# Adding a bias row with two short matmuls instead of loading it by DMA and adding it on VectorE

**Profile.** How to read it: one execution, slowest core, us unless ns; L and a number is a source line. 1 busy time by engine, 2 the same in 40 slices (tenths; PEclk the granted TensorE clock), 3 DMA queues, 4 the chain that set the end, 5 groups by cost and what they waited for, 6 DMA issues and landing times.

```text
span 2192.8 us, 23012 instructions
## 1 busy us (share of the span) xinstructions
PE 2035.9 (93%) x9027; PEld 1377.7 (63%) x9027; DVE 943.8 (43%) x1986; ACT 491.1 (22%) x784; POOL 166.5 (8%) x209
## 2 busy tenths in 40 slices
PE   5999999999999987999679999999999999789993
PEld 2787776667777773444248787666776678544441
DVE  1135027667756862111242531476676138511115
ACT  1241113433410010111133410134343000111112
POOL 2000000000000002000340000000000000200004
PEclk8999999999999988999889999999999999799997
DMA  9761012332264337999751111132323430689974
GB/s 346 245 217 46 30 48 83 119 110 93 69 211 144 134 116 292 363 356 359 259 167 58 59 36 39 37 128 93 110 87 106 144 125 29 245 308 366 358 284 162
DMA packets 172697, 360.92 MB, mean 165 GB/s; under 512 B 11536, under 2 KB 124816, under 8 KB 161648
## 3 DMA queue, kind: packets, MB, share of 16 engines
q1 hardware_dynamic: 145808, 269.43, 35.4%
q0 software_dynamic: 19408, 64.70, 8.2%
q10 hardware_dynamic: 7376, 25.33, 2.8%
HBM read 303.52 MB, written 58.52 MB: 165 GB/s over the span
## 4 chain that ended last, share of the span: by engine, by line
PE 79%; DMA 10%; DVE 6%; issue 1%; POOL 1%; ACT 1%; SPq 1%; ACTq 0%; DVEq 0%; POOLq 0%
PE PS L932 75%; DMA ring<-in_expert_w_up_dram 6%; PE PS L936 4%; DMA const<-in_const_dram 1%; DMA mg<-rows 1%; DVE ar L1535 1%; POOL rows L908 1%; DVE xr L665 1%; DMA xr<-out_y_dram 1%; DMA rows<-br,posi 1%; DMA br<-rows,posi 1%; DVE xr L538 1%; PE PS L632 1%; DVE st L667 0%; DVE ar L663 0%
## 5 line engine op out<-in xcount | busy, mean ns | idle before, releaser
L932 PE MATMUL PS<-hT,ring 128*128 128x320 f32 (+1 forms) x2624 | 716.8, 436 | 3.1 <-DVE vec L1588 1.6
L932 PEld LDWEIGHTS PS<-hT,ring 128*128 128x128 f32 (+1 forms) x2624 | 486.3, 188 | 209.8 <-issue 6.7
L932 PE MATMUL PS<-ring,mg 128*128 128x512 f32 (+1 forms) x1552 | 553.0, 511 | 22.8 <-DMA ring<-in_expert_w_up_dram 9.1
L932 PEld LDWEIGHTS PS<-ring,mg 128*128 128x128 f32 x1552 | 290.8, 192 | 232.0 <-issue 202.1
L538 DVE SCALAR_TENSOR_TENSOR xr<-ring,cs,xr 128x256 f32<-128x256 f32 x560 | 246.7, 482 | 10.0
L932 PE MATMUL PS<-br,ring 128*128 128x320 f32 x768 | 215.6, 434 | 0.8 <-DVE br L1732 0.8
L932 PEld LDWEIGHTS PS<-br,ring 128*128 128x128 f32 x768 | 145.1, 190 | 64.2 <-issue 4.2
L1330 ACT ACTIVATE xr<-PS 128x256 f32<-128x256 f32 (+1 forms) x108 | 56.0, 524 | 554.0 <-PE PS L932 553.9
L932 PE MATMUL PS<-ring,hT 128*128 128x256 f32 x800 | 177.4, 381 | 1.7 <-DVE ar L1535 1.7
L1535 DVE TENSOR_TENSOR mg<-PS,mg 128x256 f32<-128x256 f32 x38 | 16.1, 425 | 377.2 <-ACT mg L1330 365.5
L932 PEld LDWEIGHTS PS<-ring,hT 128*128 128x128 f32 x800 | 150.5, 190 | 26.3 <-issue 5.5
(11 more groups left out here) (216 smaller groups left out, 1509.5 us busy)
## 6 DMA issues: line engine op xcount, KB each, us to landing
ring<-in_w_in_dram SPq DMA_DIRECT2D x50, 1024.0 KB, 7.9
ring<-in_ada_w_dram SPq DMA_DIRECT2D x46, 1024.0 KB, 5.2
ring<-in_expert_w_gate_dram SPq DMA_DIRECT2D x38, 1024.0 KB, 8.5
ring<-in_expert_w_up_dram SPq DMA_DIRECT2D x38, 1024.0 KB, 10.7
ring<-in_expert_w_down_dram SPq DMA_DIRECT2D x38, 1024.0 KB, 5.3
rows<-br ACTq DMA_DIRECT2D x38, 512.0 KB, 9.1
mg<-rows SPq DMA_DIRECT2D x36, 512.0 KB, 11.4
rows<-const POOLq DMA_DIRECT2D x1, 13824.0 KB, 52.4
```

The costliest lines, as they stand in the source:

```text
L932: return nc.tensor.matmul(out, lhsT, rhs, start=start, stop=stop, skip_group_check=True)
```

**Starting point.**

| | us |
|---|---|
| median of 3 runs | 2197.26 |
| lowest, highest | 2194.65, 2205.29 |
| the profiled execution's own time | 2194.65 |
| its span in the profile | 2192.8 |
| TensorE (PE) busy | 2035.9 (93%) |
| TensorE weight loads (PEld) busy | 1377.7 (63%) |
| VectorE (DVE) busy | 943.8 (43%) |
| ScalarE (ACT) busy | 491.1 (22%) |
| GpSimd (POOL) busy | 166.5 (8%) |
| mean DMA rate | 165 GB/s |

**Task.**

```python
def trunk_layer(x, cond, lp, alpha, ctx):
    mod = (jax.nn.silu(cond) @ lp["ada_w"] + lp["ada_b"])[:, None, :]
    sh_a, sc_a, gt_a, sh_m, sc_m, gt_m = jnp.split(mod, 6, axis=-1)
    h = x * (1 + sc_a) + sh_a
    ...
    gates = jax.nn.sigmoid(mg).reshape(B, L, N_BRANCH, D_MODEL)
    y = jnp.sum(gates * proj, axis=2) @ lp["w_out"]
    x = layer_norm(alpha * x + gt_a * y, lp["ln1_g"], lp["ln1_b"])
    h2 = x * (1 + sc_m) + sh_m
    y2 = hier_moe(h2, ...)
    x = layer_norm(alpha * x + gt_m * y2, lp["ln2_g"], lp["ln2_b"])
```

**Change tried.** For blocks 8 to 23 the bias no longer goes through `staged`. The bias already lies in SBUF, as 48 rows of 128 in `vst` (rows 32 to 79). Two more matmuls per block accumulate it into the same PSUM rows: the weights are one column of the identity, broadcast to two columns (80 x 2), and the moving tile is `vst[0:80, :]` (80 x 128), once for each 128 columns. The 16 bias loads per layer and the waits tied to them go, the semaphore is renamed, and VectorE's move becomes a copy (or an add of 1.0 for the four scale blocks). VectorE waits only for the store of two blocks before.

```diff
@@ GpSimd's queue
-                def bias_load(b):
-
-                    pool.dma_start(staged[b % 2], A["ada_b"][l, 256 * b:256 * (b + 1)].partition_broadcast(2)).then_inc(on.mod_staged[b % 2], 16)
-
-                pool.wait_ge(on.states_in, 4)
-                for b in range(MOD_FIRST, MOD_FIRST + 2):
-                    bias_load(b)
                 for b in range(MOD_FIRST, MOD_ALL):
                     on.wait_moved(pool, ("mod", b))
-                    pool.dma_start(mod_rows[b // 4 - 2, :, 256 * (b % 4):256 * (b % 4 + 1)], staged[b % 2]).then_inc(on.mod_staged[b % 2], 16)
-                    if b + 2 < MOD_ALL:
-                        pool.wait_ge(on.mod_staged[b % 2], 16 * (2 * ((b - MOD_FIRST) // 2) + 2))
-                        bias_load(b + 2)
-                for staged_rows in on.mod_staged:
-                    pool.wait_ge(staged_rows, 16 * (MOD_ALL - MOD_FIRST))
+                    pool.dma_start(mod_rows[b // 4 - 2, :, 256 * (b % 4):256 * (b % 4 + 1)], staged[b % 2]).then_inc(on.mod_stored[b % 2], 16)
+                for stored in on.mod_stored:
+                    pool.wait_ge(stored, 16 * (MOD_ALL - MOD_FIRST) // 2)
@@ TensorE
                         for c in range(2):
-                            last = mm(ps[0:2, 0:256], cst("pick")[:, c:c + 2], acc[b % 2][:, 256 * c:256 * (c + 1)], c == 0, c == 1)
+                            mm(ps[0:2, 0:256], cst("pick")[:, c:c + 2], acc[b % 2][:, 256 * c:256 * (c + 1)], c == 0, False)
+                        for ct in range(2):
+                            r = V_ADA + 2 * b + ct
+                            last = mm(ps[0:2, P * ct:P * (ct + 1)], ident[0:V_NORM, r:r + 1].to_broadcast([V_NORM, 2]), vst[0:V_NORM, :], False, ct == 1)
                     last.then_inc(on.filled, 1)
@@ VectorE
-                    dve.wait_ge(on.mod_staged[b % 2], 16 * (2 * ((b - MOD_FIRST) // 2) + 1))
+                    if b >= MOD_FIRST + 2:
+                        dve.wait_ge(on.mod_stored[b % 2], 16 * ((b - MOD_FIRST) // 2))
                     if b // 4 - 2 == 2:
-                        moved(V.scalar_tensor_tensor(out=staged[b % 2], in0=ps[0:2, 0:256], scalar=1.0, in1=staged[b % 2], op0=ALU.add, op1=ALU.add))
+                        moved(V.tensor_scalar(staged[b % 2], ps[0:2, 0:256], 1.0, None, ALU.add))
                     else:
-                        moved(tt(staged[b % 2], ps[0:2, 0:256], staged[b % 2], ALU.add))
+                        moved(V.tensor_copy(staged[b % 2], ps[0:2, 0:256]))
```

More of the change, by code:

```diff
@@ L452, in __init__ @@
                 self.y_stored = [sem(f"y_stored{i}") for i in range(2)]
-                self.mod_staged, self.mod_rows_in = [sem(f"mod_staged{i}") for i in range(2)], sem("mod_rows_in")
+                self.mod_stored, self.mod_rows_in = [sem(f"mod_stored{i}") for i in range(2)], sem("mod_rows_in")
                 self.experts_done, self.h2_stored = sem("experts_done"), sem("h2_stored")
```

**Forecast.** The prediction took TensorE to bound the stage; removed loads counted nothing, and 128 added instructions cost 16.4 to 17.7 us, perhaps a little less. So 2197 + 16 = 2213 us, between 2205 and 2221.

**After the run.** New time over old: 1.0069, so slower.

The changed kernel is slower. Its median is 2214.37 us over 7 runs, against 2202.14 us over 7 runs of the kernel before; the medians are 12.2 us apart. The ratio, an estimate over the runs and not the quotient of these two medians, is 1.0069, with a 95% interval of 1.0046 to 1.0093, which is +15 us (+10 to +20). All 16 recorded executions of the changed kernel took from 2207.12 to 2225.83 us, and no recorded one of the kernel before took longer than 2205.76 us. The two profiled executions have spans of 2192.8 and 2205.3 us, 12.5 us apart.

What follows compares the result with a forecast made beforehand.

Steps and rivals of the forecast that it cites:

- TensorE bounds the stage: Stage of the change, both layers: TensorE busy for all of a 100 us window, VectorE 69 us, ScalarE 37 to 41 us.
- The removed loads are worth nothing: GpSimd's queue waited 47.6 us for its stores before the next bias load; no row shows VectorE waiting; counted as nothing.
- Nothing gives the time back later: Behind the stage: the rest of the layer begins when the merge ends, and shifts by as much.
- The price of one instruction: Added bias matmuls on TensorE: 128 instructions at 0.128 to 0.138 us each, 16.4 to 17.7 us in all.
- The rival of overlapping light matmuls: Added matmuls overlap at 0.069 us each, costing 8.8 us, time 2206 us; chance of within 0.5% was 0.22.

**Why the prediction was right, and where its sum was too high.**

The forecast was 2213 us, between 2205 and 2221, with a chance of 0.75 for slower by over 0.5%. The median measured was 2214.37 us; the ratio of 1.0069 lies beyond 0.5%, though the low end of its interval, 1.0046, does not. That forecast and median are 1 us apart is in part luck: the forecast started from 2197 us and added 16, while the median of the kernel before, over more runs, was 2202.14 us and the stages grew by 13.6 us.

**The cause.** The change made the kernel slower by 15 us (ratio 1.0069, interval 1.0046 to 1.0093) because it put 64 float32 matmuls, 128 instructions, on TensorE in the two stages where TensorE is what everything waits for. Added to the kernel before with nothing removed, these matmuls alone gave the ratio 1.0070 (1.0045 to 1.0095); the changed kernel without them gave 0.9995 (0.9981 to 1.0010). In the traces each of the two stages, from its first selector matmul to VectorE's last product of the merge, grew by 6.8 us, 13.6 us together.

**TensorE bounds the stage: right.** The forecast read this from windows with TensorE busy for 100 of 100 us at a granted clock of 1.00, and from 0.4 us of its waiting for VectorE over 340 us (the same view has a second such row, also of 0.4 us, which changes nothing). Issuing the bias matmuls twice lengthened the stages by 13.8 and 13.7 us, twice the 6.8: every added instruction counts in full where there is no slack.

**The removed loads are worth nothing: right.** The forecast saw GpSimd's queue waiting 47.6 us for its stores, but nobody waiting for that queue. With the matmuls in place, the stages took 399.0 and 392.8 us with the bias loads, their waits and the old VectorE operation kept, and 398.9 and 392.8 us without them. So 32 DMA loads with their waits were taken out, and the path did not get shorter.

**Nothing gives the time back later: right.** From the first merge's end to the second stage it took 687.0 us before and 687.4 us after, and from the second merge's end to the end of the span 395.3 and 393.8 us.

**The price of one instruction: too high.** The sum took 0.128 to 0.138 us for an instruction with 128 moving columns, from the busy time of neighbouring groups divided by their counts, and came to 16.4 to 17.7 us, used as 16. The stages show 6.8 / 64 = 0.106 us, and 13.8 / 128 = 0.108 us where the bias matmuls were issued twice; that is 0.107 us, or 13.6 us in all. The measured ratio, +15 us with an interval of +10 to +20, holds both; the lengths of the stages decide. The error is in the reading of the busy row. TensorE's timeline before shows one block (start, duration of the run of instructions):

```profile
345.05 4.47 PE L932 MATMUL PS<-br,ring 128*128 128x320 f32 x16
349.44 1.02 PE L932 MATMUL PS<-xr,const 128*2 128x256 f32 x4
350.40 0.44 PE L932 MATMUL PS<-ar 128*64 128x128 f32 x4
```

and after:

```profile
349.79 1.02 PE L922 MATMUL PS<-xr,const 128*2 128x256 f32 x4
350.65 0.60 PE L922 MATMUL PS<-vst,const 80*2 80x128 f32 x4
351.19 0.44 PE L922 MATMUL PS<-ar 128*64 128x128 f32 x4
```

Before, 0.96 us pass from the selector's start to the start of the next work; after, with the bias matmuls behind it, the selector hands over after 0.86 us, that is 0.215 us for each of its four instructions of 256 columns. The trace before could have told this spacing. Cut to 350.35 to 350.45 us, its timeline shows the last of the four selector instructions, three spacings behind the first, (350.09 - 349.44) / 3 = 0.217 us, and the first two of the next job:

```profile
350.09 0.38 PE L932 MATMUL PS<-xr,const 128*2 128x256 f32 x1
350.40 0.33 PE L932 MATMUL PS<-ar 128*64 128x128 f32 x2
```

The other 0.10 us is an edge, paid once at the handover to the next job. Before, it stood behind the selector; after, it moved behind the bias group, which belongs to the same job: 351.19 - 350.65 = 0.54 us for four instructions at 0.107 and the same edge. The block grew by 0.44 us, close to the 0.43 us of the columns alone. The edge is not special to two-column weights. The 16 instructions with 128-column weights and 320 moving columns ahead of the selector have it too: at the selector's rate they take 0.269 us each, an estimate, and from their start to the selector's 349.44 - 345.05 = 4.39 us passed, 0.09 more than 16 x 0.269. What makes the edge was not tested. The selector's busy time of 1.02 us in this block holds the edge of 0.10 us and 0.06 us in which it overlaps what follows. Halving its busy share of 0.256 us charged half of both to new instructions that add neither. The new group's own busy time, 19.3 us, misleads in the same way; issued twice, the group shows 33.2 us, and the second half costs 13.9 us.

```profile
L922 PE MATMUL PS<-vst,const 80*2 80x128 f32 x256 | 33.2, 272 | 0.0
```

The Trainium skill, "Perfetto Trace Analysis", section "Identifying the Most-Contended Engine", says that matmul busy time is no good measure of how close a kernel is to roofline, because pipelined instructions look smaller in the trace. This case agrees that busy time misleads, but here it misled upward: a busy share per instruction was 20 to 40% above what an added instruction cost (0.128 and 0.151 against 0.107 us). The same page, section "Engine Utilization", gives the array an output rate of 307.2 G elements/s, halved for FP32_LOW_HIGH. If each of the two instructions of a float32 matmul passes its columns at that halved rate, an estimate from the page is 128 x 128 / 153.6 G = 0.107 us for 128 columns, and the 0.107 us of the stages agrees.

**The rival of overlapping light matmuls: refuted.** Products with 64-column weights had passed at 0.069 us each, and had the new ones done so, the time would have been 2206 us. They cost 0.107 us. The price follows the moving columns: with 64 of them in place of 128 the stages grew by 3.4 us each in place of 6.8, 0.053 us per instruction. Why the other products pass faster was not tested, but the trace before shows a difference: they start in pairs, as the two at 350.40 us above, which of 0.323 us each take 0.33 us together. The kernel sends their outputs in turn to partitions 0 to 63 and 64 to 127 of the slot (`ps[64 * j:64 * j + 64, 0:P]`), while all bias matmuls write to partitions 0 and 1. So it may be the two halves, and not the light weights, that let them overlap; no run separates the two.

**What to carry to other kernels.**

Before work moves from a side queue to the engine that bounds a stage, look for who waits for the side queue: here it waited 47.6 us for its own stores and nobody waited for it, so that removing it gave 0 and the replacement cost its full 13.6 us. To price a short matmul that joins others, take the spacing of starts from the timeline, inside a run of instructions, and not the busy time of a small group divided by its count, which holds the edge behind the run and its overlap with what follows. And to compare two executions of a long kernel at this resolution, compare lengths of the touched stage: these agreed to 0.1 us, where the whole times of the kernel before spread from 2193.64 to 2205.54 us.

**What the runs showed that was not expected.**

The weight load of the bias matmuls takes 0.084 us for two columns (the middle value below), and yet an instruction with 64 moving columns added only 0.053 us to the stage. With these half-width matmuls the timeline shows the four loads beginning at 349.46 us, 0.21 us ahead of their matmuls and while the selector's matmuls were still running, so loads and matmuls overlap. It also shows the same edge (349.99 - 349.67 = 0.32 = 4 x 0.053 + 0.11):

```profile
L922 PEld LDWEIGHTS PS<-vst,const x128: 82/84/88, 332.4 to 1701.7; 80*2 80x2 f32 x128
...
349.46 0.41 PEld L922 LDWEIGHTS PS<-vst,const 80*2 80x2 f32 x4
...
349.67 0.39 PE L922 MATMUL PS<-vst,const 80*2 80x64 f32 x4
349.99 0.44 PE L922 MATMUL PS<-ar 128*64 128x128 f32 x4
```

The Trainium skill, "TensorE: Matmul & The Clock Gate", section "Step-by-step: what each phase is for", has the next weights load while the current matmul runs; the loads that begin 0.21 us ahead of their matmuls agree. In a run of only four, such a lead can hide part of the loads, so whether a long run of 64-column matmuls would be held to 0.084 us each was not measured.

Part of the spread between executions lies before the stage: in two of the six profiled ones TensorE waited 4.9 to 5.0 us for one weight block of the input projection between 40 and 100 us, and reached the stage about 7 us late. One of these two kernels has neither the bias loads nor the bias matmuls, the other has both, and the kernel before and the changed one were profiled without this wait, so it does not follow from the change.
